# Hybrid decoder block on 8 cores: two loads and one VectorE product change places in the conformer part

### Which function is being tuned?

```python
h = rmsnorm(x, norm_mix_g)
z, xbc, dt_raw, glu = split(h @ w_in)
y = ...                                  # Mamba-2 scan of z, xbc, dt_raw
a, g = split(glu)
u = a * sigmoid(g)                       # GLU
u = causal_depthwise_conv(u, cf_conv_w, cf_conv_b)          # width 31
u = silu(layernorm(u, cf_ln_g, cf_ln_b))
x = x + concatenate([y, u]) @ w_out
q = rmsnorm(x, norm_xattn_g) @ w_q       # cross-attention
k, v = split(rmsnorm(mem, norm_mem_g) @ w_kv)
x = x + softmax(q @ k.T / 16) @ v @ w_o
hf = rmsnorm(x, norm_ffn_g)
x = x + (silu(hf @ w_gate) * (hf @ w_up)) @ w_down
out = rmsnorm(x, norm_final_g)
```

### What does the change do?

Three things differ. On VectorE, LayerNorm's product of a chunk (`ln_mul`) is issued before the GLU of the same chunk of the next tile instead of behind it. On GpSimd, the second half of w_kv, its columns for the values, is issued only when the output projection of tile 2 is done, where all of it was issued when the last GLU matmul was done. On SyncE, x of tile 0 (2 MB, read back from HBM into `x_res[1]`) is issued behind the loads of tile 3's x, where it stood before the stores of tile 2.

```diff
@@ dve_cf, the loop over chunks of tile m @@
             for c in range(8):
                 if c < 7:
                     ln_sub(m, c + 1)
+                ln_mul(m, c)
                 if m < 3:
                     dve_glu(dve, m + 1, c)
-                ln_mul(m, c)
@@ pool_cf @@
         pool.wait_ge(*s_ga.at(3, 7))
         for q in range(4):
+            if q == 2:
+
+                pool.wait_ge(*s_om.at(2, 7))
             pool.dma_start(out=wkv[:, :, q * 512:(q + 1) * 512], in_=w_kv_v[:, :, q * 512:(q + 1) * 512]).then_inc(*l_wkv[q].dma())
@@ sp_cf, the loop over tiles @@
             if m < 2:
                 sp_load_h(sp, m + 2)
-            if m == 2:
-
-                sp.wait_ge(*s_ga.at(3, 7))
-                sp_load_res(sp, 1)
             if m == 3:
...
                 for h in range(2):
                     sp.dma_start(out=x_res[0][:, 4 * h:4 * h + 4, :], in_=xT_v[:, 4 * h:4 * h + 4, 3 * MT:4 * MT]).then_inc(*l_x3[h].dma(3))
+
+                sp.wait_ge(*s_ga.at(3, 7))
+                sp_load_res(sp, 1)
                 break
```

### What does the profiler show before the change?

The page is one execution under the profiler, slowest core; times in us unless marked ns, Lnnn a source line. Parts: engine busy times, 40 slices in busy tenths (PEclk is TensorE's granted clock), DMA queues, the critical chain, the costliest instruction groups (busy, mean ns, idle before and its releaser), DMA issues.

```text
span 1605.7 us, 23972 instructions; the slowest of 8 cores (1592.0 to 1605.7 us)
## 1 busy us (share of the span) xinstructions
PE 1409.0 (88%) x8390; PEld 660.7 (41%) x8390; DVE 865.2 (54%) x1216; ACT 596.7 (37%) x951; POOL 246.4 (15%) x170
## 2 busy tenths in 40 slices
PE   3898998989894779998977889989999999999974
PEld 1343444545453433343433334434444444444431
DVE  5155647888878726667572335544434434434445
ACT  2455555666764533232313344443111111111233
POOL 1343545353335110000000010000000000000000
PEclk8899999999997989999998999999999999999986
DMA  8811211110106968312195374005040312131013
GB/s 143 195 53 43 91 65 54 34 67 15 40 14 119 176 170 109 103 56 94 38 186 144 51 168 68 1 1 79 1 70 10 57 23 40 20 41 20 1 61 150
DMA packets 85684, 115.28 MB, mean 72 GB/s; under 512 B 8768, under 2 KB 55872, under 8 KB 83776
## 3 DMA queue, kind: packets, MB, share of 16 engines
q0 software_dynamic: 47856, 41.45, 18.7%
q1 hardware_dynamic: 36272, 71.37, 14.0%
q10 hardware_dynamic: 1440, 0.92, 0.2%
HBM read 129.49 MB, written 25.69 MB: 97 GB/s over the span
## 4 chain that ended last, share of the span: by engine, by line
PE 62%; DVE 13%; ACT 9%; issue 9%; DMA 5%; POOL 1%; DVEq 1%; ACTq 0%; SPq 0%; POOLq 0%
PE PS L71 62%; ACT L77 3%; DVE sb_RA L89 3%; DMA xr_s<-sb_xp 2%; DVE sb_R L86 2%; DVE sb_t L80 2%; DMA sb_RA<-xT_prev 2%; DVE sb_RX L80 2%; ACT sb_R L77 1%; DMA sb_R<-w_in 1%; DVE sb_RA L86 1%; ACT sb_RK L77 1%; DVE sb_Sst L80 1%; ACT sb_RB L77 1%; PE PS L74 1%
## 5 line engine op out<-in xcount | busy, mean ns | idle before, releaser
L71 PE MATMUL PS<-sb_R 128*128 128x512 bf16 (+2 forms) x2096 | 433.1, 357 | 28.5 <-DVE sb_R L86 9.4
L71 PEld LDWEIGHTS PS<-sb_R 128*128 128x128 bf16 x2096 | 184.1, 99 | 248.8 <-issue 60.1
L77 ACT ACTIVATE sb_sg<-PS 128x512 bf16<-128x512 f32 x88 | 52.5, 597 | 367.5 <-PE PS L71 364.4
L80 DVE TENSOR_TENSOR sb_aT<-PS,sb_sg 128x512 bf16<-128x512 f32 x88 | 60.8, 691 | 237.4 <-PE PS L71 231.2
L71 PE MATMUL PS<-sb_aT,sb_R 128*128 128x512 bf16 x704 | 165.1, 392 | 14.2 <-DVE sb_x_res L80 7.1
L71 PE MATMUL PS<-sb_RA 128*128 128x512 bf16 x592 | 146.6, 384 | 21.0 <-ACT sb_xbcT L77 7.8
L71 PE MATMUL PS<-sb_R,sb_Wob 128*128 128x512 bf16 x512 | 123.7, 396 | 13.3 <-ACT sb_R L77 12.1
L71 PEld LDWEIGHTS PS<-sb_aT,sb_R 128*128 128x128 bf16 x704 | 70.4, 100 | 103.6 <-issue 30.2
L71 PE MATMUL PS<-sb_R,sb_RA 128*128 128x512 bf16 x480 | 106.5, 379 | 1.0 <-DVE sb_R L86 0.9
L77 ACT ACT_TABLE_LOAD x69 | 88.5, 1283 | 27.6 <-PE PS L71 12.8
L80 DVE TENSOR_TENSOR sb_x_res<-sb_x_res,PS 128x512 f32<-128x512 f32 x112 | 75.8, 687 | 36.2 <-PE PS L71 36.0
(11 more groups left out here) (155 smaller groups left out, 1797.3 us busy)
## 6 DMA issues: line engine op xcount, KB each, us to landing
sb_RA<-xT_own SPq DMA_DIRECT2D x10, 1024.0 KB, 6.7
sb_RA<-xT_prev SPq DMA_DIRECT2D x8, 1024.0 KB, 8.9
sb_xp<-xT_own SPq DMA_DIRECT2D x24, 256.0 KB, 3.2
xr_s<-sb_xp SPq DMA_DIRECT2D x24, 256.0 KB, 3.2
hT_s<-sb_R SPq DMA_DIRECT2D x5, 1024.0 KB, 9.1
sb_R<-w_in POOLq DMA_DIRECT2D x9, 512.0 KB, 22.4
yT_s<-sb_ynT SPq DMA_DIRECT2D x16, 256.0 KB, 2.1
sb_R<-hT_s SPq DMA_DIRECT2D x4, 1024.0 KB, 9.3
```

The source lines that it names most:

```text
L71: return Quiet() if self.e is None else self.e.matmul(out=out, lhsT=lhsT, rhs=rhs, start=start, stop=stop)
L77: return Quiet() if self.e is None else self.e.activation(**kw)
L80: return Quiet() if self.e is None else self.e.tensor_tensor(**kw)
```

### How fast was the old version?

| | before |
|---|---|
| runs, us | 1610.08, 1608.88, 1780.96 |
| median | 1610.08 |
| profiled execution, its own time | 1607.22 |
| its span, slowest core (4) | 1605.7 |
| spans of all cores | 1592.0 to 1605.7 |
| spans of cores 3 and 6 | 1603.8, 1604.2 |
| TensorE matmul, busy | 1409.0 us, 88% of the span |
| VectorE, busy | 865.2 us, 54% |
| ScalarE, busy | 596.7 us, 37% |
| GpSimd, busy | 246.4 us, 15% |
| mean DMA traffic | 72 GB/s |

### Faster or slower?

The edit saved 1.4% of the run time.

| | before | after |
|---|---|---|
| median, us | 1609.69 | 1585.26 |
| lowest | 1608.88 | 1582.59 |
| ratio after / before | | 0.9862, 95% interval 0.9849 to 0.9875 |
| spans of all cores | 1592.0 to 1605.7 | 1569.9 to 1584.7 |

The kernel is 1.4% faster, 22.2 us by the ratio (1.38% of 1609.69), between 20.1 and 24.3 us by its interval. One execution of the kernel before was slow, at 1780.96 us, as some executions in most of the experiments were; the ratios and the times of the experiments leave such executions out. The forecast was 15.5 us, and its range, 1585 to 1604 us, holds the measured median of 1585.26 by only 0.3 us.

A forecast was written before the change was run, and what follows sets the result against it. TensorE was taken to set the pace, held up in two places. 8 us of DMA wait, 1.5 of clock and 6 of LayerNorm order make 15.5; 1610.1 less that is 1594.6, predicted as 1594.5 us, range 1585 to 1604.

The forecast's parts named there:

- The waits in tile 2's output projection would nearly go: Tile 2's output projection: nearly all of TensorE's wait for squares, 11.6 us on core 4 and 7.9 on core 3, goes.
- 8 us of wait and 1.5 us of clock: Tile 2's output projection: the slowest core loses 8 us of DMA wait and 1.5 us through a higher granted clock.
- The order is worth 2 us in each of three tiles: End of the GLU of tiles 0 to 2: product first lets swish start earlier, about 2 us three times, 6 us.
- come no later, since the tanh paces them: VectorE, tiles 0 to 2: GLU and its copies are not delayed by putting the product first; no size given.
- The moved loads reach no new wait: After tile 2's output projection: the moved transfers have room, and no new wait should reach TensorE, though some jitter may.
- Core 4's larger gain would not count in full: Whole kernel: the three slowest cores lie within 2 us, so core 4's larger gain counts only in part.
- 4 of 6 MB: DMA in tile 2's output projection: the change takes 4 of the 6 MB of w_kv and tile 0's x out.

### Why was the prediction right in direction and low in size?

The main cause of the measured 22.2 us (ratio 0.9862, interval 0.9849 to 0.9875) is two independent gains in the conformer part. Issuing the two loads later is worth 14.0 us, and putting LayerNorm's product ahead of the GLU is worth 9.2 us. Each was measured with that part alone, at ratios of 0.9913 and 0.9943. The forecast had 9.5 us (8 of wait, 1.5 of clock) and 6 us for them, 15.5 in all, so both terms were too small.

- **The waits in tile 2's output projection would nearly go: right.** In the kernel before VectorE waited 17.3 us for pieces of x on core 4, and TensorE 11.6 us for squares. With both loads later and nothing else changed, VectorE's wait is gone and TensorE's is 0.4 us. In the full change 3.1 us of TensorE's wait remain on that core. Of these 1.2 us are short waits in the output projection, of the kind that tile 1 has too, set by the pace of VectorE's copies and adds. The other 1.9 us come in tile 3's convolution, behind pieces of x. With the new order tile 2's stores begin 3 us sooner behind the issue of the keys' half of w_kv; that this is the reason is likely, but was not tested.
- **8 us of wait and 1.5 us of clock: the clock term was too small.** This is the first step that failed in size. From tile 2's output to the keys core 4 went from 70.4 to 55.1 us and core 3 from 66.6 to 55.0. TensorE's waits for squares had been 11.6 and 7.9 us, so 3.7 us are left on each core. They match the slow clock: the prediction took 0.86 from a window in which TensorE stood still for half of the time, but much of the cost lies behind the waits, in tile 3's convolution, where the granted clock stood at 0.66 to 0.68 from 844 to 859 us and 32 short matmuls took 3.53 us that take 1.91 at full clock, and the next 64 took 5.46 that take 3.64.
- **The order is worth 2 us in each of three tiles: the mechanism was incomplete.** This is the second step that failed. It counted swish and TensorE's pause. The measured gain is 4.6, 3.7 and 3.0 us in the three output stages. The figure for tile 2 holds with the loads later; with the loads as they were the new order shortened that stage by 1.0 us only, since VectorE still waited for x. In the old order two chains ended within 1 us of each other: TensorE's, with 3 us of pause and 1.7 to 2.8 us lost to the slow clock behind it, and VectorE's, in which GLU's copies alternate with the adds. Filling the pause with idle matmuls brought the clock back (33 matmuls in 7.28 us instead of 10.03) and shortened the stages by 0.6, 0 and 0 us. Leaving out 3.5 us of copies shortened them by 0.1, 0.8 and 0.5. The new order moved both chains: in tile 1's output stage swish came 4.7 us earlier, copies and first add 3.62 us earlier (729.38 against 733.00), and the stage became 3.7 us shorter. VectorE's chain sets what is left: in each of the three stages, in the new order as with the pause filled, the next convolution starts 22.1 to 22.2 us after VectorE's first add.
- **GLU and its copies "come no later, since the tanh paces them": too cautious.** They come earlier. The product feeds swish, and swish frees the buffer for a later subtraction; with GLU no longer between the two VectorE reached the last subtraction at 718.96 instead of 721.38 us. The tanh waits on ScalarE behind the earlier swish, so it came sooner too, and the product no longer stands between GLU and its copies.
- **The moved loads reach no new wait: right.** From the keys to the values the cores took 43.6 to 45.2 us before and take 43.6 to 45.0 us with the full change, though tile 3's x, w_q and x of tile 0 are now in flight together.
- **Core 4's larger gain would not count in full: right.** Before the change the conformer stages of the 8 cores took 276.2 to 281.1 us, after it they agree within 2 us, and core 4 lost 24.4 us there and the median core 23.2, against 22.2 us of the whole.

Which load matters was not part of the forecast beyond "4 of 6 MB", counted as they land. Later values alone gave 9.5 us, later x of tile 0 alone 4.3. The values' half is 2 MB where it lands but is read as 4 MB of f32, so the count by landed bytes treated as equal what is not. Whether the read bytes, the conversion or GpSimd's queue makes the difference stays open.

The Trainium skill, "TensorE: Matmul & The Clock Gate", Part 1, says that the array runs at either 1.2 or 2.4 GHz, and that matmuls of 512 columns then start 426.7 or 215.7 ns apart. The traces agree: with the two loads later 33 matmuls behind tile 0's pause took 10.03 us, with the clock at 0.50 for the first 4 us, and 7.28 us at 1.00 once the pause was filled, which is some 216 ns from start to start. The Trainium skill, "DMA: Bandwidth & Descriptors", section on queues, rings and completion order, says that an engine takes turns between the queues it has work for. The trace fits that, though it doesn't show the turns: in the kernel before, pieces of x took about twice as long to land while w_kv and x of tile 0 were being loaded. These are the transfers of tile 1's output, 715 to 760 us, and then of tile 2's, 800 to 860 us, both core 4 (count, size, median us to landing; the first row stores a sum, the second loads a piece):

```profile
xr_s<-sb_xp SPq DMA_DIRECT2D x7, 256.0 KB, 2.0
sb_xp<-xT_own SPq DMA_DIRECT2D x6, 256.0 KB, 3.0
```

```profile
xr_s<-sb_xp SPq DMA_DIRECT2D x8, 256.0 KB, 4.4
sb_xp<-xT_own SPq DMA_DIRECT2D x4, 256.0 KB, 5.4
```

### What carries over to other kernels?

When an engine's pause is to be removed, look for the second chain that ends just behind it, here VectorE's copies and adds: each chain's surplus alone was worth under 1 us, and the change that moved both gave 3 to 5. Price a pause of TensorE by the matmuls behind it (here 1.7 to 2.8 us), not by the clock inside it, and then ask whether another engine lets the stage end sooner. Transfers that are needed late should be issued late where a round trip of small stores and loads paces the engines, and not weighed by landed bytes alone: of two loads of 2 MB each as landed, moving the one converted from 4 MB of f32 gave 9.5 us and moving the plain one 4.3.

### What did the hardware show that was not expected?

The DMA was idle in the pause of tile 0 (0 GB/s, share 0.00). There 0.88 and 2.48 us of idle time on TensorE, parted by one matmul, were followed by a granted clock of 0.50 for 4 us. The similar pause of tile 1 (0.47 and 2.47 us) cost less: the clock was 0.57 over the 4 us behind it, and those 33 matmuls took 8.97 us against 10.03. Which part of that difference the shorter first idle makes was not tested. Ten matmuls whose result nobody reads, put into the pause, kept the clock at 1.00 through the same stretch, at no cost in time to the stage.
